# Recurrent heads of a gated mixer: one table load per chain, splits between the steps of the second chain, head steps in other slots

**Profile.** The page is one execution under the profiler, slowest core; times in us unless marked ns, Lnnn a source line. Parts: engine busy times, 40 slices in busy tenths (PEclk is TensorE's granted clock), DMA queues, the critical chain, the costliest instruction groups (busy, mean ns, idle before and its releaser), DMA issues.

```text
span 2656.6 us, 30449 instructions
## 1 busy us (share of the span) xinstructions
PE 2457.5 (93%) x11896; PEld 1966.5 (74%) x11896; DVE 1598.7 (60%) x1911; ACT 1232.7 (46%) x1362; POOL 181.0 (7%) x182
## 2 busy tenths in 40 slices
PE   6999999999899999899999989899969999999858
PEld 4888888888777787688888888778656666666646
DVE  5776764655667647553323346433369888888843
ACT  3224322223455545442222244432258888888732
POOL 1001000000000000000000100000013212122010
PEclk8999999999999999899999999999969999999969
DMA  6752655542222122122222232123269999999731
GB/s 247 245 190 80 206 174 169 178 156 69 64 64 80 64 80 77 45 68 97 95 96 83 92 100 80 51 68 107 110 229 396 399 396 398 397 401 402 312 123 56
DMA packets 249083, 447.77 MB, mean 169 GB/s; under 512 B 13936, under 2 KB 214540, under 8 KB 222604
## 3 DMA queue, kind: packets, MB, share of 16 engines
q1 hardware_dynamic: 239356, 414.75, 43.5%
q0 software_dynamic: 5344, 18.09, 2.1%
q10 hardware_dynamic: 4272, 13.37, 1.3%
HBM read 429.40 MB, written 16.78 MB: 168 GB/s over the span
## 4 chain that ended last, share of the span: by engine, by line
PE 70%; DMA 10%; DVE 8%; ACT 6%; issue 4%; POOL 0%; ACTq 0%; SPq 0%; POOLq 0%; DVEq 0%
PE pj L2056 17%; PE pj L2058 17%; PE pj L2057 17%; DMA eraw<-in_w_dram 9%; ACT ew_hi L1004 3%; DVE ew_lo L1687 2%; PE pj L2538 2%; PE pj L2540 1%; PE pj L2539 1%; PE M L2155 1%; PE M L2046 1%; PE M L2255 1%; PE M L2530 1%; PE M L2256 1%; ACT w_hi L816 1%
## 5 line engine op out<-in xcount | busy, mean ns | idle before, releaser
L1342 DVE TENSOR_TENSOR w_lo<-raw,w_hi 128x1024 fp32r<-128x1024 f32 (+1 forms) x300 | 356.1, 1219 | 485.3 <-ACT w_hi L816 484.5
L2056 PE MATMUL pj<-h_hi,w_hi 128*128 128x512 f32 x1488 | 599.9, 403 | 23.6 <-DVE w_lo L1342 16.9
L2057 PE MATMUL pj<-h_lo,w_hi 128*128 128x512 f32 x1488 | 583.7, 392 | 0.0
L2058 PE MATMUL pj<-h_hi,w_lo 128*128 128x512 f32 x1488 | 583.7, 392 | 0.0
L1687 DVE TENSOR_TENSOR ew_lo<-eraw,ew_hi 128x2048 fp32r<-128x2048 f32 x198 | 451.9, 2288 | 69.9 <-ACT ew_hi L1004 67.7
L1004 ACT ACTIVATE ew_hi<-eraw 128x2048 fp32r<-128x2048 f32 x198 | 378.6, 1914 | 64.9 <-PE pj L2264 25.4
L816 ACT ACTIVATE w_hi<-raw 128x1024 fp32r<-128x1024 f32 (+1 forms) x300 | 298.8, 1036 | 178.1 <-PE pj L2058 147.4
L2056 PEld LDWEIGHTS pj<-h_hi,w_hi 128*128 128x128 f32 x1488 | 282.4, 190 | 90.8 <-issue 33.0
L2058 PEld LDWEIGHTS pj<-h_hi,w_lo 128*128 128x128 f32 x1488 | 281.7, 189 | 60.9
L2057 PEld LDWEIGHTS pj<-h_lo,w_hi 128*128 128x128 f32 x1488 | 282.5, 190 | 58.7 <-issue 2.2
L2255 PE MATMUL M<-ew_hi,xgT 128*128 128x512 f32 x528 | 212.3, 402 | 1.9 <-DVE xgT L1692 1.9
(11 more groups left out here) (469 smaller groups left out, 3562.9 us busy)
## 6 DMA issues: line engine op xcount, KB each, us to landing
eraw<-in_w_dram SPq DMA_DIRECT2D x198, 1024.0 KB, 11.8
raw<-in_ada_w_dram SPq DMA_DIRECT2D x48, 1024.0 KB, 5.2
raw<-in_f_w_in_dram SPq DMA_DIRECT2D x44, 1024.0 KB, 5.0
raw<-in_w_in_dram SPq DMA_DIRECT2D x20, 1024.0 KB, 5.1
raw<-in_f_w_out_dram SPq DMA_DIRECT2D x16, 1024.0 KB, 5.1
raw<-in_m_w_in_dram SPq DMA_DIRECT2D x16, 1024.0 KB, 5.4
raw<-in_a_w_in_dram SPq DMA_DIRECT2D x12, 1024.0 KB, 5.2
y_rows<-ytok ACTq DMA_DIRECT2D x33, 256.0 KB, 6.4
```

The lines of the kernel that those rows point to most:

```text
L1342: V.send(TN(w_lo[:, q % 4, 0:z - b, :], raw[:, n % 3, b - s0:z - s0, :], w_hi[:, q % 4, 0:z - b, :].bitcast(F32), ALU.subtract), s("lo_rea ...
L2056: mm(o, wh, hi[:, k, :], start=k == 0, stop=False)
L2057: mm(o, wh, lo[:, k, :], start=False, stop=False)
L2058: ins = mm(o, wl, hi[:, k, :], start=False, stop=k == G["nk"] - 1)
```

**Old kernel.**

| | before |
|---|---|
| median of the runs | 2656.74 us |
| the profiled execution, its own time | 2658.32 us |
| span of its trace | 2656.6 us |
| TensorE busy, whole span | 2457.5 us (93%) |
| VectorE busy | 1598.7 us (60%) |
| ScalarE busy | 1232.7 us (46%) |
| TensorE busy in the stretch 1612 to 1785 us | 156.68 of 173.00 us, mean granted clock 0.95 |
| TensorE busy from 1785 to 1900 us | 115.00 of 115.00 us, clock 1.00 |

**Reference program.**

```python
def hgrn2_branch(q, f_raw, i_in, og, lb, norm_g):
    qf = silu(q);  f = lb + (1.0 - lb) * sigmoid(f_raw)
    log_f = log(f);  k = 1.0 - f;  v = i_in
    b = cumsum(log_f, axis=2)                  # inside a chunk of 64 tokens
    q_dec = qf * exp(b);  k_inv = k * exp(-b);  k_end = k * exp(b_last - b)
    att = where(mask, einsum('bcthk,bcshk->bchts', q_dec, k_inv), 0)
    o_intra = einsum('bchts,bcshv->bcthv', att, v)
    dS = einsum('bcshk,bcshv->bchkv', k_end, v)
    # scan over the chunks: S = exp(b_last) * S + dS
    o = o_intra + einsum('bcthk,cbhkv->bcthv', q_dec, s_starts)
    o = o * rsqrt(mean(o * o, axis=-1) + EPS) * norm_g
    return o * sigmoid(og)
...
merged = sigmoid(gate_a) * (y_a @ w_up_a) + sigmoid(gate_b) * (y_b @ w_up_b)
```

**Change tried.** Six things are changed. The first chain begins with a load of the joint table. The normalization of a head (`hg_k3`) is cut into three parts, squares, root and high part, and the root loads the joint table first. In head 1 the squares come ahead of the second query activation (as before), but the root and the high part now come behind it, so that the second chain shares the root's table. In the second chain both engines put the splits of gate_a 1 (group g + 3) between the steps, one half after the logarithm (ScalarE) or the running sum (VectorE), the other further on. In hg_og 0 the splits of the group after the next come ahead of the copy of head 0; in gate_b 0 the splits and the squares of head 3 come ahead of the sigmoid. On TensorE the steps of head 0 move one slot later (the scores from the last slot of hg_og 0 to slot 0 of hg_og 1, the state from slot 1 to slot 2 there, the output from its last slot to slot 0 of hg_f 1, the norm from slot 0 to slot 1 there), and those of head 3 one slot earlier.

```diff
@@ -971,12 +971,19 @@
                 act.wait_ge(s("yn_ready"), n + 1)
                 V.send(A(mid_hi[:, 2 * (n % 4):2 * (n % 4) + 2, :], yy[n % 4][:, :, :], ACT.Copy), s("mid_hi_ready"))
 
-            def hg_chain(jp):
-
+            def hg_chain(jp, g):
+
+                if jp == 0:
+                    ln_table()
                 act.wait_ge(s("hf_f"), jp + 1)
                 V.send(A(fk[:, :, :], fk[:, :, :], ACT.Ln), s("lnf_ready"))
+                if jp:
+                    hg_k3_high(1)
+                    advance(g + 3, groups[g + 3]["subs"][0][0] + 1)
                 act.wait_ge(s("bcum_ready"), jp + 1)
                 V.send(A(fk[:, :, :], bcum[:, :, :], ACT.Exp), s("eb_ready"))
+                if jp:
+                    advance(g + 3)
                 act.wait_ge(s("qd_ready"), jp + 1)
                 V.send(A(fk[:, :, :], bcum[:, :, :], ACT.Exp, scale=-1.0), s("enb_ready"))
                 V.send(A(dlast[:, :, :], bcum[:, :, :].rearrange("p a (c t) -> p a c t", t=HC)[:, :, :, HC - 1], ACT.Exp),
@@ -988,11 +995,16 @@
                 act.wait_ge(s("hg_scores"), n + 1)
                 V.send(A(ketok[:, :, :], M[:, 1, :].rearrange("p (b k) -> p b k", k=P), ACT.Copy), s("ketok_ready"))
 
-            def hg_k3(n):
+            def hg_k3_squares(n):
                 act.wait_ge(s("hg_out"), n + 1)
                 V.send(A(hsq[:, :], M[:, 0, :], ACT.Square), s("osq_ready"))
+
+            def hg_k3_root(n):
+                ln_table()
                 act.wait_ge(s("osum_ready"), n + 1)
                 rsqrt(rstd[:, :], M[:, 1, :], 1.0 / P, s("orstd_ready"))
+
+            def hg_k3_high(n):
                 act.wait_ge(s("on_ready"), n + 1)
                 V.send(A(yb_hi[:, n, :], o_n[:, n, :], ACT.Copy), s("yb_hi_ready"))
 
@@ -1232,20 +1244,24 @@
                     V.send(A(fk[:, :, :], banks, ACT.Sigmoid), free)
                     if j == 1:
                         advance(g + 2)
-                        hg_k3(1)
+                        hg_k3_squares(1)
                 elif k == "hg_q":
                     act.wait_ge(*done)
                     V.send(A(qd[:, :, :], banks, ACT.Silu), free)
                     advance(g + 2)
-                    hg_chain(j)
+                    if j == 1:
+                        hg_k3_root(1)
+                    hg_chain(j, g)
                 elif k == "hg_og":
                     act.wait_ge(*done)
                     V.send(A(sog[:, 2 * j:2 * j + 2, :], banks, ACT.Sigmoid), free)
+                    advance(g + 2)
                     if j == 0:
                         hg_k1(0)
                     else:
-                        advance(g + 2)
-                        hg_k3(0)
+                        hg_k3_squares(0)
+                        hg_k3_root(0)
+                        hg_k3_high(0)
                 elif k == "gate_a":
                     if j >= 2:
                         act.wait_ge(*read_out(group_no["up_b", 2 if j == 3 else 0]))
@@ -1253,7 +1269,9 @@
                     V.send(A(gate_of(j), banks, ACT.Sigmoid), free)
                     if j == 1:
                         advance(g + 2)
-                        hg_k3(2)
+                        hg_k3_squares(2)
+                        hg_k3_root(2)
+                        hg_k3_high(2)
                 elif k == "up_a":
                     if j < 2:
                         advance(g + 2)
@@ -1262,11 +1280,14 @@
                     if j:
 
                         act.wait_ge(s("mid_ready"), groups[group_no["up_b", j - 1]]["pair"] + 1)
+                    else:
+                        advance(g + 2)
+                        hg_k3_squares(3)
                     act.wait_ge(*done)
                     V.send(A(sgb[:, :, :], banks, ACT.Sigmoid), free)
                     if j == 0:
-                        advance(g + 2)
-                        hg_k3(3)
+                        hg_k3_root(3)
+                        hg_k3_high(3)
                 elif k == "up_b":
                     mid_high(G, g, sgb[:, :, :], m2_hi[:, 2 * j:2 * j + 2, :])
                 elif k == "pg":
@@ -2498,11 +2523,11 @@
                         (hg_scores, hg_dstate, hg_out, hg_norm)[step_of](n)
 
 
-            HG_HOOKS = {("hg_og", 0): {3: [(0, 0)]}, ("hg_og", 1): {1: [(1, 0)], 3: [(2, 0)]},
-                        ("hg_f", 1): {0: [(3, 0)], 3: [(0, 1)]}, ("hg_q", 1): {1: [(1, 1)], 3: [(2, 1)]},
+            HG_HOOKS = {("hg_og", 1): {0: [(0, 0)], 2: [(1, 0)]},
+                        ("hg_f", 1): {0: [(2, 0)], 1: [(3, 0)], 3: [(0, 1)]}, ("hg_q", 1): {1: [(1, 1)], 3: [(2, 1)]},
                         ("gate_a", 0): {0: [(3, 1)]},
                         ("gate_a", 1): {0: [(0, 2)], 2: [(1, 2)]}, ("up_a", 1): {0: [(2, 2)], 1: [(3, 2)]},
-                        ("gate_b", 0): {1: [(0, 3)], 2: [(1, 3)], 3: [(2, 3)]}, ("up_b", 0): {0: [(3, 3)]}}
+                        ("gate_b", 0): {0: [(0, 3)], 1: [(1, 3)], 2: [(2, 3)], 3: [(3, 3)]}}
 
 
             def y_sum_begun(r, h):
```

**Estimate beforehand.** The prediction took TensorE to bound the stretch, standing still 16.3 us in four waits. Gains of 4 (first chain), 5.8 (second chain) and 3.4 us (head 3), about 13 us, gave 2643 us, range 2637 to 2650.

**After the run.** About level: a run takes 0.46% less time than it did.

The changed kernel takes 2645.21 us (median of five runs, 2642.87 to 2649.06) against 2656.74 us before (five runs, 2656.26 to 2658.67), a ratio of 0.9954 with a 95% interval of 0.9941 to 0.9967: 11.5 us less, between 8.8 and 15.7.

A forecast was written before the change was run, and what follows sets the result against it.

The forecast's parts named there:

- First chain: Scores of head 0: spared load gives nothing; two k-tiles (2.8 us) fill most of the 3.3 us wait; gain about 4 us.
- Second chain: At gate_a 1: splits no longer last, some 3 us wait for the gate_a 0 sigmoid; 8.7 becomes 3, gain about 5.8 us.
- The inserted splits: In the second chain: splits of gate_a 1 push the gate_a 0 sigmoid back, against spared loads; no size of its own.
- The way to the other side: Second chain: splits delay the gate_a 0 sigmoid, bank wait 7 us or more longer than old split wait; 2662 us; slower 0.04.
- Table loads: Spared loads: nothing at the first chain, gate_a 0 sigmoid earlier at the second (unsized), 1.28 us less at head 3.
- Head 3: Low part of head 3: one slot earlier, one load less; wait 4.3 to about 2 us, perhaps 1 from clock; 3.4 us.

**Why the prediction was right in its sum, and which of its steps missed.**

The prediction was 2643 us, with a range of 2637 to 2650; the kernel took 2645.2 us. Its sum was 13 us: 4 at the first chain, 5.8 at the second, 3.4 at head 3. The stretch of the heads, from the first query activation to the high part for up_b 0, became 13.04 us shorter (141.03 to 127.99), in pieces of 4.1, 5.6 and 3.3 us, cut at the squares of head 1 and at the sigmoid of gate_a 1. On to the same write for up_b 1 it became 13.90 us shorter (158.56 to 144.66), and all of the further 0.9 us belongs to head 3. By the prediction's own figures the second term is 5.7 and the third 3.3 us, and twelve matmuls of 0.24 us are 2.9 us; none of this moves the sum. That the time itself was met within 2.2 us is partly luck: single runs of the changed kernel lie between 2642.87 and 2649.06 us.

**The main cause.** TensorE bounds this stretch, and it stood still 16.3 us of it behind work of ScalarE and VectorE; after the change 5.9 us. These 10.4 us are most of the gain. The rest, 2.6 us in the stretch and 0.9 us just behind it, lies outside the waits, nearly all of it at two places where TensorE had run at the lower clock behind a long wait. At the scores of head 0 it gave 1.4 us; eight small matmuls took 2.08 us behind the wait of 3.3 us (granted clock 0.50) and 1.16 us behind one of 0.6 us (1.00):

```profile
1651.89 2.08 PE L2206 MATMUL M<-qd,fk 128*128 128x128 f32 x8 [3.35 <-DVE ke L1656]
```

```profile
1654.13 1.16 PE L2231 MATMUL M<-qd,fk 128*128 128x128 f32 x8 [0.63 <-DVE ke L1679]
```

At head 3 it gave 1.9 us: behind the wait of 4.3 us the granted clock was 0.51 for 4.7 us, behind the one of 1.8 us it was 1.00. No single part made the gain. With one part undone in the changed kernel the time on to up_b 1 grew by 6.3 us (hand loads of the joint table taken out, so that the logarithm and the exponential load theirs one by one), 3.4 us (slots and order of head 3), 2.8 us (splits of gate_a 1 behind the chain), 2.7 us (slots of head 0) and 2.2 us (root of head 1 ahead of the second query activation, with the one load more that this needs). These add to 17.4 us, more than 13.9, since the parts depend on each other.

**First chain, right.** The prediction said that the spared table load gives nothing there and that two k-tiles ahead of the scores fill the wait. In the changed trace ScalarE waits 2.55 us for the running sum instead of 1.25, the load's 1.28 us turned into idle time. With only the slots of head 0 put back, the old wait of 3.3 us, 0.6 us in the changed kernel, returned whole, and the piece up to the squares of head 1 went from 55.60 to 59.72 us, 4.1 us as forecast. Only 2.7 us of this reached the end of the stretch: in that execution the clock did not fall behind the later wait for the sigmoid of gate_a 0, which spared 1.5 us, and whether the slots had a part in that is not shown.

**Second chain, right in size, wrong in the share of its causes.** The prediction laid the wait of 7.2 us for gate_a 1 to its splits, which stood behind the chain and the sigmoid, and said that afterwards TensorE waits some 3 us for that sigmoid. It waits 3.2 us. But the place of the splits makes only 2.8 of the 5.6 us that this piece became shorter: with the splits put back behind the sigmoid, the wait for them was 5.6 us, not 7.2. The rest lies in how early the chain starts: VectorE began the running sum 10.8 us after the squares of head 1, where it had been 14.2 us before. One table load in place of four serves the root of head 1 and the log and the exponentials of the chain, and the second query activation comes ahead of the root, while TensorE still works on the sum that the root needs. With single loads, or with the root ahead of that activation again, the sum began 2 us later.

**The inserted splits, a missed step.** The prediction said that they push the sigmoid of gate_a 0 back. They do not: it starts 75.00 us into the stretch with them and 75.03 us without. ScalarE waits there for VectorE (4.59 us with the splits put back behind the sigmoid, 3.63 with them in the chain), and a split takes 1.05 us. The way to the other side that the prediction named as the strongest, a bank wait longer than the old split wait, did not come about for the same reason.

**Table loads, undersized.** The prediction counted one load, 1.28 us, at head 3 and gave the loads at the second chain no size of their own. With single loads the stretch grew by 4.7 us: by 2.0 us up to the sigmoid of gate_a 0, and TensorE waited 1.3 us more for head 2's output ahead of the scores of head 3 and 1.3 us more for the low part of head 3. Behind that wait the lower clock cost 1.6 us more. Seven loads of 1.28 us, 9.0 us in all, lay there. In the kernel before, joint tables alone, with six loads spared, gave 1.7 us in the stretch and 2.4 us on to up_b 1.

**Head 3, right in its wait, undersized in the clock.** 3.4 us were forecast, some 2.3 from the wait and perhaps 1 from the clock. The wait fell from 4.3 to 1.8 us, and a new one of 0.3 us for head 2 came ahead of the scores, moved one slot earlier, which the prediction did not name: 2.3 us in all. The clock gave 1.9 us, 1.0 ahead of the mark at up_b 0 and 0.9 behind it, so head 3 is worth 4.2 us. With slots and order put back and the joint table kept the wait was 3.0 us, so one load's worth, 1.3 us, is the table and the rest the slots and the order, which were not told apart.

**What stays open.** The kernel's median fell 11.5 us, the stretch 13.0 and, on to up_b 1, 13.9. The interval of the ratio (0.9941 to 0.9967, 8.8 to 15.7 us) holds all three. In the eight traces the stretch begins between 1632.94 and 1639.95 us although the work ahead of it is the same. The spread builds up in steps at several places; in the changed kernel's trace 2.6 us of delay against the kernel before were there at ScalarE's first write of `cgate`, at 62.51 against 59.90 us. Its cause is not known. Why the clock falls behind one wait of 3.2 us and not behind another is not known either.

**What to carry to other kernels.**

In a chain that alternates between two engines, a queue in program order has idle places. Work that another engine will need soon, such as weight splits, may fit into them: here it cost the chain nothing (75.00 us to its end with the splits, 75.03 without), and behind the chain it cost 2.8 us. So look for the idle time that the partner engine ends. A spared table load or a shifted step is worth what the wait behind it shows, with the lower clock that may follow, and not its own duration: joint tables gave 2.4 us alone and 6.3 us once the steps between were reordered. Where runs scatter by several microseconds, measure a part by a stretch of the trace between two marks that stand in every variant, and put the end mark behind the last slow matmul: the first mark here missed 0.9 us of the gain, and 1.5 us of what the slots and order of head 3 are worth.

**What the runs showed of the hardware.**

The lower clock behind a wait is not decided by the length of the wait alone. Behind a wait of 3.17 us, in the changed kernel, the 512-column matmuls of gate_a 1 started 0.43 us apart, and behind one of 3.19 us for the same sigmoid, in the kernel with the slots of head 0 put back, 0.23 us apart. The windows of the two traces, from just ahead of the wait to the scores of head 2, the first kernel first (start and end, length, busy time of TensorE, weight loads, VectorE, ScalarE and GpSimd with counts, granted clock, DMA share, GB/s):

```profile
1712.70:1720.40 7.70, 4.53 (x14) 3.49 (x14) 5.89 (x5) 4.19 (x4) 0.00 (x0) 0.78 0.29 88
```

```profile
1710.85:1717.05 6.20, 3.01 (x14) 2.37 (x14) 5.90 (x5) 4.20 (x4) 0.00 (x0) 1.00 0.21 71
```

The granted clock is 0.78 in the first, which means time at the lower of the two levels, 1.2 GHz, and 1.00 in the second, 2.4 GHz throughout. The difference of 1.5 us is as large as some of the parts that were measured here, so a part is better read from the waits and the stretch together. The fall can also come after the wait, while TensorE is at work again: in the changed kernel with the hand loads of the joint table taken out, behind a wait of 3.05 us for the low part of head 3, the granted clock was 1.00 for the first 1.27 us of matmuls and 0.53 for the 3.64 us behind them.

Between the logarithm and the exponential of a root, a change of tables cost its load and no more. Before the change the logarithm in the root of head 1 ended at 1701.82 us, and the exponential began at 1703.13 us behind a load of 1.28 us; after it, with no load between, the two times are 1701.44 and 1701.47 us. The lines before:

```profile
1701.13 0.69 ACT L826 ACTIVATE rstd<-M,epsc 128x512 f32<-128x512 f32 x1 [1.79 <-PE M L2235]
1701.84 1.28 ACT L827 ACT_TABLE_LOAD   x1
1703.13 0.63 ACT L827 ACTIVATE rstd<-rstd 128x512 f32<-128x512 f32 x1
```

The Trainium skill, page "ScalarE: Activation LUTs", section "What ACT_TABLE_LOAD costs", states about 1283 ns for the load, which agrees with the 1.28 us here, and about 1380 ns of drain on top of it for every switch; the trace shows no such drain here, 1.31 us from end to start in all, and the measurement decides.
